# Adding up the squares of five norms on GpSimd instead of TensorE, in a two-layer decoder trunk on eight cores

## The chip, the cores and the metric

The kernel runs on the eight cores of one Trainium2 chip. Each core computes one of the eight batch rows by itself, with its own copy of the weights. The metric is the device time of the slowest core, in microseconds.

## The reference

Six sub-layers stand one behind the other. Each is a norm before, a function, a norm behind and a gated addition into x:

```python
def rmsnorm(x, g):
    y = xf * lax.rsqrt(jnp.mean(xf * xf, axis=-1, keepdims=True) + EPS)
    return (y * g.astype(F32)).astype(x.dtype)

def sublayer(x, fn, mod_k, g_pre, g_post, res_weight):
    shift, scale, gate = mod_k[:, 0, None, :], mod_k[:, 1, None, :], mod_k[:, 2, None, :]
    h = rmsnorm(x, g_pre) * (1.0 + scale) + shift
    y = rmsnorm(fn(h), g_post)
    return x + res_weight * gate * y

def swiglu(h, w_in, w_out):
    a, b = jnp.split(h @ w_in, 2, axis=-1)
    return (jax.nn.silu(a) * b) @ w_out
```

x is 2048 positions by 1024 channels for each of 8 batch rows. Sub-layers 0, 2, 3 and 5 are swiglu with a hidden width of 2816. Sub-layer 1 is a pooling mixer beside a spatial gating mixer. Sub-layer 4 is a state space mixer with a gated linear unit. shift, scale and gate come out of a product of silu(c) with `ada_w`.

## The kernel before

**Tiling.** Channels lie on the 128 partitions, so x is eight tiles k = 0 to 7 of 128 channels. The 2048 positions are two halves p = 0, 1 of 1024, and each of them two columns nn = 0, 1 of 512. A sub-layer s and a half p make a pair (s, p), and every stage works on a pair. Matmuls are 128x128 by 128x512 in bfloat16 with float32 results in PSUM, eight banks of 512 columns. The first product of a swiglu (`win`, L467) goes over m = 0 to 21; for each m and nn there are two tiles of eight matmuls, one for silu and one for the gate, in banks 0 to 3. ScalarE applies the silu (L1016), VectorE multiplies by the gate (L1386, from PSUM), and the second product (`wout`, L510) follows. The order of TensorE's stages is win(0,0), wout(0,0), win(0,1), wout(0,1), the first mixer, win(2,0), wout(2,0), win(2,1), wout(2,1), win(3,0) and so on.

**A norm in front (`PRES`).** For each nn, ScalarE squares the eight tiles of x into bfloat16 (`x_squares`, L1201), and TensorE adds them over channels by eight matmuls with a matrix of ones (`pre_sums`, L799) into bank 6 + nn. ScalarE makes the factor by Ln and Exp (`x_scale`, L1206 and L1209), VectorE multiplies x by it (`times_scale`, L1481), and ScalarE applies scale and shift (`scaled`, L1228). The squares pass through two slots of 1 KB a partition: from the third on a square waits for the sum two back. There are twelve such norms; the first, (0,0), is done while x is loaded.

**A norm behind (`JOINS`).** The squares of the result come from VectorE (L1399) or ScalarE. For the pairs in `CHAINED`, GpSimd adds up squares 0 to 6 in float32 (`add`, L2095) and TensorE sums two tiles, 6 and 7; for the others it sums eight. Then VectorE scales the result (L1457) and adds it into x (L1469) (`add_to_x`). The norm (s, p) of `JOINS` stands directly ahead of the next norm of `PRES`; ScalarE's squares wait for the additions into x.

**Where the norms of the change stand.** (0,1) is worked on during win(0,0), (1,0) during win(0,1), (2,1) during the later part of win(2,0), (3,0) during win(2,1), (3,1) during win(3,0). Their results are needed a stage later.

**Order.** Each engine is one in-order queue. Its order is written out by hand: `PLAN` is a string for each engine, in which a letter names a strand (for TensorE d dense, s small, x mixer, n the sums of `PRES`, p those of `JOINS`; for ScalarE e evictions; for VectorE g gates, m coefficients; for GpSimd r the issues of weight tiles, a the adds) and a number how many steps of it follow. A dense step of `win` is four matmuls. GpSimd issues the weight tiles into a ring of four slots (L2031); an issue waits until TensorE has used the slot. The coefficients (m) are products on VectorE with an accumulated result (L1561, in the opening L1547), each on a tile of `ada_w` that SyncE loads.

Of the kernel before, what the change touches and what calls it, by code (L numbers as in the profile page):

```python
# [83 lines left out]
class Sb:  # L84
# [18 lines left out]
d n16 d83 s8 d6 n d n s16 n2 d2 n d n s8 d n d n d6 s16 d3 s8 d8 s16 d4 s8 d9 s16 d3 s8 d9 s16 d5 s8 d8 s16 d3 s8 d9 s16 d5 s8 d7 s16 n2 d2 n d n d n  # L103
d n d2 n2 d110 p d3 p d6 p d3 p d16 n2 d2 n d n d n d2 n2 d2 n d n d n d3 n d3 n d7 n d4 n d3 n d n d122 x2 d s x2 d x20 d2 x4 d46 x6 d2 s x2 d s x2
d3 s d x2 d s d x2 d7 s d x2 s8 x4 d6 s d11 s d3 s8 d3 p d4 p d3 s5 d2 p s4 d2 s4 d4 s4 p d8 n d2 p d p d n p n d2 n d n d p n d n d2 n d p n d n d2 n
d p d2 n d2 p d3 n p4 n2 p2 n p2 d p d15 n d4 n2 d3 n2 d2 n d n d n d2 n2 d11 n2 d3 n2 d3 n d n d s d8 s d13 s4 d s4 d8 s d3 s5 d2 s4 d9 s d4 s5 d2 s4
d10 s d5 s5 d2 s4 d26 p d2 p d2 p d2 p d2 p d2 p d2 p d2 p d2 p d2 p d2 p d2 p d2 p d2 p d2 p d2 p d17 n d n d n d n d2 n2 d2 n d n d n d n d9 n2 d8 n
d4 n d2 n d n d125 p d2 p d7 p d3 p d16 n2 d2 n d n d n d2 n2 d2 n d2 n d n d6 n d3 n d7 n d3 n d n d3 n d210 p d2 p d7 p d3 p d16 n2 d2 n d n d n d2
n2 d2 n d n d n d6 n2 d8 n d3 n d2 n d n d214 p d2 p d7 p d3 p d16 n2 d2 n d n d n d2 n2 d2 n d n d n d6 n2 d8 n d2 n d n d2 n d68 s16 d3 s8 d2 s8 d11
s2 d3 s16 d9 s10 d2 s8 d10 s2 d4 s16 d9 s10 d2 s8 d10 s2 d7 s16 d6 s2 d s8 d s8 d10 s2 d15 s2 d74 p d2 p d5 p d3 p d3 n d n d n p2 d2 n d n d2 n d p n  # L110
d n d2 n p d2 n d8 p n d n d p d p d3 n d p n d2 n d n d p d9 p d7 p d p d2 p d p d5 p d2 p d2 n2 d2 n d n d6 n d n d2 n2 d2 n d n d13 n2 d2 n2 d2 n d
n d17 s16 d3 s8 d2 s8 d6 s2 d7 s16 d7 s10 d s8 d12 s2 d4 s16 d9 s2 d s8 d s8 d12 s2 d s16 d12 s2 d s8 d s8 d12 s2 d14 s2 d145 p d2 p d2 p d4 p d7 n2
d7 n2 d4 n d n d4 n d n d4 n2 d5 n d n d4 n d n d3 n d n d5 p d3 p d7 p d p d216 p d10 p d43 p d3 p d43 p2
""",
    "act": """
e n2 e3 n35 e4 s e s2 e s2 e9 s e n2 s2 n e n s n2 s n2 e n4 e s5 e2 s3 e s2 e2 s3 e s2 e2 s2 e s3 e2 s e s2 e s2 e s e s2 e s2 e s e s2 e s n2 s n2 e
n3 e n e n e n5 e n4 e n6 e17 n e n e n e n e n2 e n3 e n4 e n4 e n e2 n e n e n2 e n3 e n3 e n4 e n4 e n4 e26 x10 s x2 s2 x2 s9 e s5 e s17 e6 x2 s x
s x s e x s e x2 s x e x e s e x e s e2 s n5 e4 q2 e n q n e n2 e q n e n2 e q n e n4 e q e n e q e2 n q2 e q2 n2 q2 n q2 n2 q n12 e4 n9 e4 n2 e2 n2 e
n2 e n e n3 e n e4 n2 e2 n2 e s n e n s e s2 n s n e n11 e2 n s24 e2 s5 e s2 e3 s2 e3 s e s e3 s e s e38 n e n e n e n e n e n3 e n4 e n3 e n e n2 e2
n e n e n2 e n3 e n3 e n4 e n4 e n4 e21 n e n e n e n e n2 e n3 e n3 e n3 e n2 e n e2 n e n2 e n2 e n e n e n5 e n4 e n4 e n2 e41 n e n e n e n e n2 e  # L120
n3 e n4 e n3 e n2 e2 n e n2 e n2 e n e n e n5 e n4 e n4 e n2 e42 n e n e n e n e n2 e n3 e n4 e n3 e n2 e2 n e n3 e n e n e n3 e n4 e n4 e n4 e n e23
s2 e3 s2 e3 s2 e3 s e s e3 s e s e2 s2 e2 s2 e2 s2 e14 n5 e2 n2 q2 n2 e n q n2 e n q n2 e n e q n2 e q2 e n q n2 e n q n e n e q n e n e q2 n e q n2 q
n2 e n2 q n2 e n2 e q n7 e n3 e n e2 n e n e n2 e n3 e n e n2 e n e n e n e n e n2 e n8 e2 n3 e n4 e n e5 s2 e3 s2 e3 s e s e3 s2 e3 s2 e3 s e s e3 s2
e3 s e s e18 q e q e q e q e q e q e q e q e q e q e q e q e q e q e q e q n4 e n2 e n2 e n2 e n4 e2 n4 e n2 e n11 e n3 e n e n6 e n e n e n e49 n e n
e6 n e n e7 n2
# [103 lines left out]
def program(nc, known):  # L229
# [45 lines left out]
    with contextlib.ExitStack() as st:  # L275
# [169 lines left out]
        def acc_free(s, p, nn):  # L445

            if (s, p) == (5, 0):
                return vm, ("mod", 5, 23)
# [1965 lines left out]
```

## Time and profile before

| | |
|---|---|
| median of three runs | 2397.74 us (2395.42 to 2399.31) |
| profiled execution, span of its slowest core | 2401.4 us |
| spans of the eight cores | 2377.7 to 2401.4 us |
| busy: TensorE, VectorE, ScalarE, GpSimd | 96%, 54%, 41%, 14% |
| products with ones in front norms (L799) | 192 |
| adds on GpSimd (L2095) | 114 |

The profile is one execution on its slowest core, core 1. Its own time is its span; the other times are those of separate runs. Times in a timeline are the start in us from the beginning of the span and then the duration in us; what stands in brackets is the idle time of the engine before the instruction and what ended it. Matmuls are pipelined, so 0.38 us of one overlaps the next.

### The profile page before, as it was taken

How to read it: one execution, taken by the hardware profiler on the slowest of the kernel's cores; microseconds unless marked ns; L12 is line 12 of the kernel's file. 1: busy time of each engine (PE TensorE's matmuls, PEld its weight loads, DVE VectorE, ACT ScalarE, POOL GpSimd, SP SyncE). 2: the span in 40 equal slices, each digit the busy share in tenths (PEclk: the TensorE clock that was granted, in tenths of full speed). 3: DMA queues.
4: the chain of work that ended last, by engine and by line, in shares of the span. 5: the costliest groups of instructions: out<-in, count | busy, mean ns of one | idle time of the engine just before them, and what ended most of it. 6: DMA issues, size and time to landing. Idle time of an engine off the chain costs nothing.

```text
span 2401.4 us, 33920 instructions; the slowest of 8 cores (2377.7 to 2401.4 us)
## 1 busy us (share of the span) xinstructions
PE 2297.4 (96%) x11353; PEld 1053.3 (44%) x11353; DVE 1307.1 (54%) x2351; ACT 994.0 (41%) x1505; POOL 337.9 (14%) x469
## 2 busy tenths in 40 slices
PE   3899999999889999999999999999999999999997
PEld 0354444444334444444444444444443444444446
DVE  4687264337766452778273327376274971185215
ACT  4345154243882651641173127243286341354111
POOL 0000311022000004000400130001200001330112
PEclk9999999999899999999999999999999999999999
DMA  8967768755534567668756677877657766449532
GB/s 243 180 141 157 150 135 170 166 103 128 145 67 71 123 134 131 133 151 179 151 124 140 131 140 187 178 168 146 108 121 191 180 153 111 72 78 228 102 59 77
DMA packets 146986, 333.16 MB, mean 139 GB/s; under 512 B 54257, under 2 KB 61169, under 8 KB 146818
## 3 DMA queue, kind: packets, MB, share of 16 engines
q0 software_dynamic: 50544, 162.19, 42.5%
q1 hardware_dynamic: 96274, 168.81, 22.8%
q8 instruction: 96, 1.57, 0.3%
q14 instruction: 72, 0.59, 0.1%
HBM read 454.29 MB, written 40.40 MB: 206 GB/s over the span
## 4 chain that ended last, share of the span: by engine, by line
PE 81%; DVE 6%; DMA 4%; ACT 4%; issue 3%; SPq 1%; DVEq 0%; ACTq 0%; POOLq 0%
PE ps L467 44%; PE ps L510 20%; PE ps L530 3%; PE ps L716 2%; PE ps L662 2%; DVE xT_sb L1469 1%; PE ps L799 1%; PE ps L646 1%; PE ps L580 1%; DMA HB<-Cd_scr 1%; PE ps L592 1%; DMA xT_sb<-ada_r 1%; DMA xT_sb<-xT 1%; PE ps L485 1%; PE ps L568 1%
## 5 line engine op out<-in xcount | busy, mean ns | idle before, releaser
L467 PE MATMUL ps<-HA,ring 128*128 128x512 bf16 x2752 | 610.5, 380 | 2.9 <-ACT HA L1228 1.5
L467 PE MATMUL ps<-HB,ring 128*128 128x512 bf16 x2688 | 597.9, 381 | 5.3 <-ACT Ureg L1016 5.3
L510 PE MATMUL ps<-Ureg,ring 128*128 128x512 bf16 x2464 | 540.9, 379 | 1.5 <-DVE xT_sb L1412 1.4
L1386 DVE TENSOR_TENSOR Ureg<-ps,Ureg 128x512 bf16<-128x512 f32 x352 | 241.9, 689 | 437.6 <-PE ps L467 350.2
L1016 ACT ACTIVATE Ureg<-ps 128x512 bf16<-128x512 f32 x352 | 208.8, 596 | 559.0 <-PE ps L467 547.7
L467 PEld LDWEIGHTS ps<-HA,ring 128*128 128x128 bf16 x2752 | 267.4, 98 | 325.8 <-issue 9.8
L467 PEld LDWEIGHTS ps<-HB,ring 128*128 128x128 bf16 x2688 | 261.9, 98 | 321.5 <-issue 12.8
L510 PEld LDWEIGHTS ps<-Ureg,ring 128*128 128x128 bf16 x2464 | 240.4, 98 | 292.1 <-issue 3.4
L2031 POOL DMA_DIRECT2D ring<-win_r x176 | 93.7, 532 | 1187.0 <-PE ps L467 906.5
L1041 ACT ACTIVATE Yreg<-ps 128x512 f32<-128x512 f32 x112 | 66.8, 596 | 401.7 <-PE ps L510 401.5
L1399 DVE TENSOR_TENSOR sqt<-ps,Yreg 128x512 bf16<-128x512 f32 x98 | 67.6, 690 | 277.9 <-ACT Yreg L1041 274.4
L1561 DVE SCALAR_TENSOR_TENSOR ring<-ring,cond 128x1024 f32<-128x1024 f32 x128 | 158.0, 1234 | 39.9 <-DMA ring<-ada_r 39.8
L1201 ACT ACTIVATE rstd<-xT_sb 128x512 bf16<-128x512 f32 x176 | 106.7, 627 | 75.1 <-DVE xT_sb L1469 52.8
L2095 POOL TENSOR_TENSOR rstd<-rstd,sqt 128x512 f32<-128x512 f32 (+1 forms) x85 | 109.8, 1291 | 166.6 <-DVE sqt L1399 115.2
L1481 DVE TENSOR_TENSOR Yreg<-xT_sb,rstd 128x512 f32<-128x512 f32 x160 | 101.3, 686 | 44.2 <-ACT rstd L1209 43.8
L1457 DVE SCALAR_TENSOR_TENSOR Yreg<-Yreg,consts,rstd 128x512 f32<-128x512 f32 (+1 forms) x152 | 111.2, 731 | 13.7 <-ACT rstd L1241 13.7
L2031 POOL DMA_DIRECT2D ring<-wout_r x112 | 61.6, 550 | 369.7 <-PE ps L467 187.4
L1469 DVE TENSOR_TENSOR xT_sb<-xT_sb,Yreg 128x512 f32<-128x512 f32 (+1 forms) x152 | 101.8, 669 | 12.4 <-DVE Yreg L1457 1.0
L1016 ACT ACT_TABLE_LOAD x66 | 84.7, 1283 | 11.8 <-PE ps L467 9.3
L1578 DVE TENSOR_TENSOR xT_sb<-xT_sb 128x512 f32<-128x512 f32 (+3 forms) x112 | 83.3, 766 | 7.2 <-DVE xT_sb L1578 0.2
L1228 ACT ACTIVATE HA<-Yreg,consts 128x512 bf16<-128x512 f32 x80 | 59.6, 805 | 26.2 <-DVE consts L1554 19.0
L799 PE MATMUL ps<-rstd,consts 128*128 128x512 bf16 x176 | 63.8, 385 | 6.7 <-ACT rstd L1201 5.6
(225 smaller groups left out, 1968.9 us busy)
## 6 DMA issues: line engine op xcount, KB each, us to landing
ring<-win_r POOLq DMA_DIRECT2D x176, 512.0 KB, 6.5
ring<-ada_r SPq DMA_DIRECT2D x128, 512.0 KB, 4.6
ring<-wout_r POOLq DMA_DIRECT2D x112, 352.0 KB, 5.4
Xs_scr<-xT_sb SPq DMA_DIRECT2D x24, 512.0 KB, 8.6
xT_sb<-Xs_scr SPq DMA_DIRECT2D x24, 512.0 KB, 8.2
xT_sb<-xT SPq DMA_DIRECT2D x16, 512.0 KB, 11.9
xT_sb<-Rd_scr SPq DMA_DIRECT2D x16, 512.0 KB, 7.1
ring<-glu_r POOLq DMA_DIRECT2D x14, 512.0 KB, 5.3
```

Of the source, the lines that this page charges most:

```text
L467: i = e.matmul(PS(bank), rb(("win", s, p, m), k * 256 + which * 128), h_at(s, p, k, nn * 512), start=(k == 0), stop=(k == 7))
L510: i = e.matmul(PS(bank), rb(key, kk * 128), u_at(m, nn), start=(m == 0), stop=(m == NM - 1))
L799: e.matmul(PS(6 + nn), ones, pre_sq(s, p, nn, k), start=(k == 0), stop=(k == 7)).then_inc(*pre_sum((s, p, nn, k)))
L1016: e.activation(out=u_at(m, nn), in_=PS(bank), func=AF.Silu).then_inc(*ev(("u", s, p, m, nn)))
L1201: e.activation(out=pre_sq(s, p, nn, k), in_=x_in(s, p, k, nn), func=AF.Square).then_inc(*an(("q", s, p, nn, k)))
L1386: e.tensor_tensor(out=u_at(m, nn), in0=PS(bank), in1=u_at(m, nn), op=ALU.mult).then_inc(*gt(("gate", s, p, m, nn)))
L1457: e.scalar_tensor_tensor(out=y, in0=y, scalar=coefc(s, k), in1=r, op0=ALU.mult, op1=ALU.mult).then_inc(*vn(("py", s, p, nn, k)))
L1469: e.tensor_tensor(out=x, in0=x, in1=y, op=ALU.add).then_inc(*vn(("px", s, p, nn, k)))
L1481: e.tensor_tensor(out=t_at(s, p, k, nn), in0=x_in(s, p, k, nn), in1=pre_r(nn), op=ALU.mult).then_inc(*vn(("t", s, p, nn, k)))
L1561: e.scalar_tensor_tensor(out=mod_slot, in0=mod_slot, scalar=1.0, in1=COND.b(0, [[1, 1024]]), op0=ALU.mult, op1=ALU.mult, accum_out=modc(s, ...
L2031: e.dma_start(out=R.b(SLOT[key] * 4096, [[1, 1408 if key[0] == "wout" else 2048]]), in_=source(key)).then_inc(*ring[SLOT[key]](key))
L2095: e.tensor_tensor(out=q if j == 6 else acc, in0=acc, in1=q, op=ALU.add).then_inc(*ga(("add", s, p, nn, j)))
```

## The change

Five of the eleven later norms in front are put into a new set:

```diff
+PRE_CHAINED = {(0, 1), (1, 0), (2, 1), (3, 0), (3, 1)}
+        pre_acc = lambda nn: RS.f(0 if nn else 4096, [[1, 512]])
```

In them the square of tile 0 goes in float32 into a 2 KB accumulator, GpSimd adds squares 1 to 6 to it, the last of these adds writes bfloat16 into the slot, and TensorE sums only tiles 6 and 7:

```diff
             def pre_sums(s, p, nn, ks=range(8)):
+                first = 6 if (s, p) in PRE_CHAINED else 0
                 for k in ks:
-                    if k == 0:
+                    if k < first:
+                        continue
+                    if k == first:
                         for event in bank_done(s, p, nn):
                             w.wait_ge(*event)
-                    w.wait_ge(an, ("q", s, p, nn, k))
-                    e.matmul(PS(6 + nn), ones, pre_sq(s, p, nn, k), start=(k == 0), stop=(k == 7)).then_inc(*pre_sum((s, p, nn, k)))
+                    w.wait_ge(*((ga, ("pre", s, p, nn, k)) if first and k == 6 else (an, ("q", s, p, nn, k))))
+                    e.matmul(PS(6 + nn), ones, pre_sq(s, p, nn, k), start=(k == first), stop=(k == 7)).then_inc(*pre_sum((s, p, nn, k)))
                     yield
```

```diff
+            def pre_adds(s, p):
+                for nn in range(2):
+                    for k in range(1, 7):
+                        w.wait_ge(an, ("q", s, p, nn, k))
+                        w.wait_ge(*((ga, ("pre", s, p, nn, k - 1)) if k > 1 else (an, ("q", s, p, nn, 0))))
+                        q = pre_sq(s, p, nn, k)
+                        e.tensor_tensor(out=q if k == 6 else pre_acc(nn), in0=pre_acc(nn), in1=q, op=ALU.add).then_inc(*ga(("pre", s, p, nn, k)))
+                        yield
+
             def adds():
-                for s, p in JOINS:
+                yield from pre_adds(0, 1)
+                for (s, p), nxt in zip(JOINS, PRES[2:] + [None]):
...
+                    if nxt in PRE_CHAINED:
+                        yield from pre_adds(*nxt)
```

The squares wait for the slots by the adds instead of by the sums; in a second half the first three wait for what frees the accumulator and for the sums of the first half:

```diff
+                    chained = (s, p) in PRE_CHAINED
+                    if chained and k >= 3:
+                        w.wait_ge(ga, ("pre", s, p, nn, k - 2))
+                    elif chained and nn:
+                        if k:
+                            w.wait_ge(pre_sum, (s, p, 0, 8 - k))
+                        elif s:
+                            w.wait_ge(vn, ("py", s - 1, p, 0, 7))
+                        else:
+                            w.wait_ge(ev, "cond silu")
...
-                    e.activation(out=pre_sq(s, p, nn, k), in_=x_in(s, p, k, nn), func=AF.Square).then_inc(*an(("q", s, p, nn, k)))
+                    e.activation(out=pre_acc(nn) if chained and k == 0 else pre_sq(s, p, nn, k), in_=x_in(s, p, k, nn), func=AF.Square).then_inc(*an(("q", s, p, nn, k)))
```

The accumulators share room with factors of other norms, so `acc_free` now gives a list with one more event: a norm behind that follows also waits for the last add of the second half.

`PLAN` is written anew for four engines; SyncE's stays. On TensorE 60 n steps go (192 to 132) and on GpSimd 60 a steps come (114 to 174). The last two sums of each half stand after the same dense step as the eighth did before, or a step or so ahead of it, in (1,0), (3,0) and (3,1); in (2,1) those of the second half stand three steps later than the eighth did; in (0,1) the first half's stand eight steps after the place where its first sum stood, and those of the second half three steps after the place of its eighth. On ScalarE 22 of 479 n steps stand elsewhere against the evictions, each by one or two. On VectorE 25 of 596 n steps do, 11 of them in the opening, where the start of the string was and is:

```diff
-m n m n m2 n m n m3 n m2 n m3 n m n m n m3 n m3 n m n5 g4 s2 g2 s9 g s18 g s4 g s11 g s11 g s21 g s6 g s4 g s4 g s m s2 g s6 g s6 g s5 g s m s4 g s5 g
+m n2 m n5 m n3 m2 n2 m17 n4 g4 s2 g2 s9 g s18 g s4 g s11 g s11 g s21 g s6 g s4 g s4 g s m s2 g s6 g s6 g s5 g s m s4 g s5 g s4 g s5 m g s4 g s4 g s2 m
```

On GpSimd the a steps of the new adds stand between issues of weight tiles, for (1,0) in the order tile, two adds, tile, four adds, tile, three adds, tile, one add, tile, two adds. TensorE's s and p steps (the small setup, the state space mixer, the norms behind) move by single steps in places.

## Rows read from the trace of the kernel before

**Rows 1.** The page: busy time of each engine, and TensorE's row of slices.
```profile
PE 2297.4 (96%) x11353; PEld 1053.3 (44%) x11353; DVE 1307.1 (54%) x2351; ACT 994.0 (41%) x1505; POOL 337.9 (14%) x469
...
PE   3899999999889999999999999999999999999997
```

**Rows 2.** Spans and granted clock of the cores: slowest and fastest.
```profile
core 1: 2401.4 us, clock 0.988
core 2: 2377.7 us, clock 0.993
```

**Rows 3.** TensorE's waits: line, releaser, us in total, times, longest.
```profile
PE ps L736 <- ACT HA L1228: 26.4, 9, 18.9
```

**Rows 4.** Timeline of the opening: start us, duration us, engine, line, what.
```profile
42.50 0.69 DVE L1481 TENSOR_TENSOR Yreg<-xT_sb,rstd 128x512 f32<-128x512 f32 x1
...
55.62 1.05 POOL L2031 DMA_DIRECT2D ring<-win_r  x2 [33.32 <-DMA Ureg<-ada_r]
...
59.92 0.16 DVE L1554 SCALAR_TENSOR_TENSOR consts<-consts 128x1 f32<-128x1 f32 x1
60.00 3.09 DVE L1481 TENSOR_TENSOR Yreg<-xT_sb,rstd 128x512 f32<-128x512 f32 x5
```

**Rows 5.** Timeline of norm (0,1), first half.
```profile
116.94 1.15 ACT L1201 ACTIVATE rstd<-xT_sb 128x512 bf16<-128x512 f32 x2 [2.64 <-DMA xT_sb<-xT]
...
117.72 0.59 PE L799 MATMUL ps<-rstd,consts 128*128 128x512 bf16 x1 [4.48 <-ACT rstd L1201]
...
118.52 1.00 ACT L1320 ACTIVATE HB<-ps 128x1024 bf16<-128x1024 bf16 x1
...
129.49 1.89 PE L467 MATMUL ps<-HA,ring 128*128 128x512 bf16 x8
```

**Rows 6.** Timelines of norm (1,0), first half: ScalarE, then TensorE.
```profile
334.07 1.14 ACT L1201 ACTIVATE rstd<-xT_sb 128x512 bf16<-128x512 f32 x2
...
335.21 0.59 PE L799 MATMUL ps<-rstd,consts 128*128 128x512 bf16 x2
...
341.47 0.59 PE L799 MATMUL ps<-rstd,consts 128*128 128x512 bf16 x2
```

**Rows 7.** Windows: length, busy us of engines; (0,1), then VectorE in four norms.
```profile
116.00:131.00 15.00, 13.28 (x80) 6.93 (x81) 7.42 (x14) 9.94 (x17) 0.00 (x0) 0.77 0.44 112
...
sum 143.00, DVE 132.40; mean DVE 33.10
```

**Rows 8.** Timeline: a GpSimd add with VectorE idle.
```profile
258.27 1.15 POOL L2095 TENSOR_TENSOR rstd<-rstd,sqt 128x512 f32<-128x512 f32 x1 [4.27 <-DVE sqt L1399]
```

**Rows 9.** Timelines of places where GpSimd's adds and VectorE meet.
```profile
276.07 1.93 POOL L2095 TENSOR_TENSOR rstd<-rstd,sqt 128x512 f32<-128x512 f32 x1 [3.04 <-DVE sqt L1399]
...
277.59 0.69 DVE L1399 TENSOR_TENSOR sqt<-ps,Yreg 128x512 bf16<-128x512 f32 x1 [0.60 <-ACT Yreg L1041]
...
2110.49 1.10 DVE L1469 TENSOR_TENSOR xT_sb<-xT_sb 128x512 f32<-128x512 f32 x1
...
2112.33 1.53 POOL L2095 TENSOR_TENSOR ring<-ring,sqt 128x512 f32<-128x512 f32 x1 [3.35 <-DVE sqt L1399]
2112.94 1.86 DVE L1469 TENSOR_TENSOR xT_sb<-xT_sb 128x512 f32<-128x512 f32 x1
...
2121.48 0.73 DVE L1457 SCALAR_TENSOR_TENSOR xT_sb<-xT_sb,consts,rstd 128x512 f32<-128x512 f32 x1
...
2123.03 1.74 POOL L2095 TENSOR_TENSOR ring<-ring,sqt 128x512 f32<-128x512 f32 x1 [3.87 <-DVE sqt L1399]
...
2123.72 1.59 DVE L1457 SCALAR_TENSOR_TENSOR xT_sb<-xT_sb,consts,rstd 128x512 f32<-128x512 f32 x1
```

**Rows 10.** Windows: the stretch behind a wait of TensorE (clock: third last).
```profile
1597.00:1600.00 3.00, 3.00 (x22) 1.25 (x22) 1.22 (x3) 1.57 (x2) 0.00 (x0) 0.55 0.01 4
```

**Rows 11.** Timelines: last squares and sums of (1,0), then of (3,1).
```profile
362.09 0.63 ACT L1201 ACTIVATE rstd<-xT_sb 128x512 bf16<-128x512 f32 x1
363.55 0.63 ACT L1201 ACTIVATE rstd<-xT_sb 128x512 bf16<-128x512 f32 x1 [0.83 <-DVE xT_sb L1469]
...
364.13 0.38 PE L799 MATMUL ps<-rstd,consts 128*128 128x512 bf16 x1
...
365.21 0.38 PE L799 MATMUL ps<-rstd,consts 128*128 128x512 bf16 x1
...
1248.90 0.63 ACT L1201 ACTIVATE rstd<-xT_sb 128x512 bf16<-128x512 f32 x1 [0.34 <-PE ps L799]
...
1249.67 0.38 PE L799 MATMUL ps<-rstd,consts 128*128 128x512 bf16 x1
```

More of the change, by code:

```diff
@@ L107 @@
[L107 to L110, printed above, removed]
@@ L111 @@
[L111 to L113 removed]
+d n16 d83 s8 d7 s16 d3 s8 d4 n2 d4 s16 d3 s8 d8 s16 d4 s8 d9 s16 d3 s8 d9 s16 d5 s8 d8 s16 d3 s8 d9 s16 d5 s8 d7 s16 d10 n2 d107 p d3 p d6 p d3 p d22
@@ L114 @@
+p d8 p d43 p d3 p d43 p2
 """,
     "act": """
[L116 to L118 removed]
@@ new lines @@
+m g3 m g2 s12 m s9 g s2 m s3 g s3 m s9 g s m g s9 g m g s9 g s2 m g s6 n s n s n4 m n17 m n12 m n5 m2 n8 s16 n6 s n3 s n2 s n2 s n2 s n2 s n2 s n2 s
+n2 s n2 s n2 s n2 s n2 s n9 s14 n12 s2 g5 s4 g s6 g s3 g s4 g s6 g s4 g s g s6 g s5 g s3 g s3 g s4 g6 m4 g n3 g n2 m n g n4 g n2 g m n3 g n5 g m n4 g
+n3 g m n m n g n5 g n m n2 g n3 g m g n5 g n2 m g n g2 m g2 m g2 m g2 m g2 m g2 m g2 m g2 m g2 m g2 m g3 m g n3 g n2 m n g n4 g n4 g n3 m g m n4 g n3
+m g n4 g n4 m g n3 g n4 g m n g m g n3 g n3 g n m n g2 m g s13 g s13 g s9 g m s4 g s12 g s3 m s m s g s9 g s4 m s g s6 g s6 g s2 g m s4 g s6 g m s g
@@ L147 @@
+r a2 r a2 r a2 r a2 r a r2 a r a r a r a r a r a r a r a r32 a r a r a r a r a14
 """,
@@ L447, in acc_free @@
             if (s, p) == (5, 0):
-                return vm, ("mod", 5, 23)
-            if (s, p) == (0, 0):
-                return ev, "cond silu"
-            s0, p0 = JOINS[JOINS.index((s, p)) - 1]
-            return vn, ("py", s0, p0, nn, 7)
+                return [(vm, ("mod", 5, 23))]
+            i = JOINS.index((s, p))
+            out = [(vn, ("py",) + JOINS[i - 1] + (nn, 7)) if i else (ev, "cond silu")]
+            if nn == 0 and PRES[i + 1] in PRE_CHAINED:
+                out.append((ga, ("pre",) + PRES[i + 1] + (1, 6)))
+            return out
         def tensor(e):
@@ L1181, in squares @@
                         w.wait_ge(gt, ("yg", 1, j, nn))
-                        w.wait_ge(*(slot_free(4, 1, nn, j) if j else acc_free(4, 1, nn)))
+                        for event in [slot_free(4, 1, nn, j)] if j else acc_free(4, 1, nn):
+                            w.wait_ge(*event)
                         e.activation(out=sq_at(4, 1, nn, j) if j else acc_at(4, 1, nn), in_=y_at(4, 1, j, nn), func=AF.Square).then_inc(*q_act(("sq", 4, 1, nn, j)))
@@ L1191, in x_squares @@
                         w.wait_ge(vn, ("px", s - 1, p, 1 if (s, p) == (5, 1) else nn, k))
-                    if (s, p) == (5, 1) and k:
+                    chained = (s, p) in PRE_CHAINED
[8 more added lines that the diff above has]
+                            w.wait_ge(ev, "cond silu")
+                    elif (s, p) == (5, 1) and k:
                         w.wait_ge(pre_sum, (s, p, nn, k - 1))
-                    elif s != 5 and (s, p) != (0, 0) and k >= 2 or (s, p) == (5, 0) and k >= 2:
+                    elif not chained and s != 5 and (s, p) != (0, 0) and k >= 2 or (s, p) == (5, 0) and k >= 2:
                         w.wait_ge(pre_sum, (s, p, nn, k - 2))
@@ L1236, in y_scale @@
                 elif (s, p) not in CHAINED:
-                    w.wait_ge(*acc_free(s, p, nn))
+                    for event in acc_free(s, p, nn):
+                        w.wait_ge(*event)
                 e.activation(out=r, in_=PS(4 + nn if bank is None else bank, 0, [[1, n]]), func=AF.Ln, bias=EPS).then_inc(*an(("pln", s, p, nn)))
@@ L1397, in wout @@
                         w.wait_ge(ev, ("y", s, p, nn, j))
-                        w.wait_ge(*(slot_free(s, p, nn, j) if j else acc_free(s, p, nn)))
+                        for event in [slot_free(s, p, nn, j)] if j else acc_free(s, p, nn):
+                            w.wait_ge(*event)
                         e.tensor_tensor(out=sq_at(s, p, nn, j) if j else acc_at(s, p, nn), in0=PS(wout_bank(s, p, j, nn)), in1=y_at(s, p, j, nn), op=ALU.mult).then_inc(*gt(("sq", s, p, nn, j)))
```

57 lines of the change are left out of this document (30 added, 27 removed).

## The prediction, made before the changed kernel ran

> **What bounds the kernel now.** I read the page first: TensorE is busy 2297.4 of 2401.4 us, its row of slices is nearly all nines, VectorE stands at 54% and GpSimd at 14% [rows 1]. So a matmul taken out shortens the kernel by its own time, as long as TensorE does not then wait where it stood. The view of all cores comes next: core 1 sets the time, the least loaded one ends 24 us earlier [rows 2]. TensorE's waits say where it idles now: the longest is in the opening, 26.4 us on the first scaled inputs [rows 3]. Last, the timelines and windows around the norms that change. There the reader is to see a thing that the page hides: VectorE, at 54% over the kernel, is busy 132.4 of 143.0 us in the four stretches of the norms (1,0), (2,1), (3,0) and (3,1) [rows 7].
>
> The span stands 3.7 us above the median of 2397.74; every sum below is made against 2401.4 and then lowered by 3.7.
>
> **What leaves TensorE.** Ten halves of norms lose six of eight products with the ones matrix: 60 matmuls. From the sum that starts at 335.21 to the pair at 341.47 lie 29 matmuls, so one takes 0.216 us [rows 6]; 60 x 0.216 = 13.0 us. TensorE works without a gap there, so all of it is gain if nothing waits.
>
> **What comes to GpSimd.** 60 adds. An add of this shape takes 1.15 us when alone [rows 8]; with about 0.05 us of handing over, a chain of six takes 7.2 us. Each needs the sum before it, and from the fourth square on ScalarE waits for the add two back. So the sixth result of a half is there 7.2 us after the second square at the earliest. In (1,0) the second square ends at 335.21 (334.07 + 1.14, two squares): the chain ends at 342.4. TensorE comes to that sum after the same dense work as before, where the sums of squares 5 and 6 stood at 341.47, less five sums: 340.4 [rows 6]. It waits 2.0 us where it saves 1.3 us. GpSimd's queue also issues the weight tiles; they wait behind adds by a few us, with a ring of four tiles in hand, each good for 32 matmuls, 6.9 us, so I cost that at nothing (with the cover gone it would cost the lateness itself, up to 7 us once a norm).
>
> **What the adds do to VectorE.** This term decides. At 2110.49 an addition into x takes 1.10 us; the one at 2112.94, issued in the middle of a GpSimd add, takes 1.86, 0.76 more. A scaled product takes 0.73 us at 2121.48 and 1.59 at 2123.72, again behind a GpSimd add: 0.86 more. Both have two SBUF inputs, as everything in a norm has on VectorE except the gates. The add in turn takes 1.53 and 1.74 us, and 1.93 at 276.07, while the PSUM-reading product at 277.59 keeps its usual 0.69 beside it [rows 9]. So the two engines take turns, whole instruction by whole instruction. By this a chain of six takes some 10 us and not 7.2, and each add puts VectorE back by 0.76 to 0.86 us; I take 0.8. Lower bound 0 (adds that fall beside gates or in idle moments), upper bound 1.05 (an add's whole turn).
> The Trainium skill, "SBUF — State Buffer", section "Who interferes with whom", says the same as a rule: a VectorE instruction with two SBUF inputs and a GpSimd instruction that reads SBUF exclude each other for a whole instruction, and a VectorE instruction with at most one SBUF input does not. These rows agree. By the rule the sum is the one below; without it, it is the first rival's.
>
> **A saturated norm, worked out.** Twelve adds x 0.8 = 9.6 us more for VectorE in a norm that has 143.0 - 132.4 = 10.6 us of idle time in four, 2.65 each [rows 7]. The additions into x then come 6.95 us late at the end; the last square hangs on the last of them, and TensorE's last sum on that square. Before, this sum started 1.03 us after its square in (1,0) and 0.14 in (3,1) [rows 11]: 0.6 in the mean is the slack. The turns put the last sum after the same dense step as before in (1,0), (3,0) and (3,1), and three steps of four matmuls (2.6 us) later in (2,1). So TensorE is 6.35 us later per norm, its saved matmuls already counted: they only make it arrive earlier at the wait. Four norms: 25.4 - 2.6 = 22.8 us.
> After a gap of this size the clock is lower: behind a wait of TensorE for a transfer at 1597, 3 us ran at a granted clock of 0.55, so mostly at the lower level of 1.2 GHz: 1.35 us lost [rows 10]. Once a norm (the clock in the middle of a norm is hidden by VectorE, which is late anyway): 5.4 us.
>
> **Norm (0,1).** Its x comes by DMA; ScalarE gets it at 116.94 and TensorE's 4.48 us gap ends at 117.72 [rows 5]. VectorE is busy 7.4 of 15 us there [rows 7], so I use the chain at its own pace. TensorE now has two steps and both pieces of the small setup ahead of the sum, but ScalarE is still stuck behind x, and the setup's transposes with it (its copy ends at 119.5): about 1 us idle there. Six adds from 118.1, held once by the evictions between the squares, end near 126.4, so the sums are through at 126.9 with eight steps done. Before, six steps were done at 129.49, eight at 131.2. Gain 4.3, less one spell at the lower clock (1.35): 2.95. The second half saves 1.3 us, but its last sum and the table load behind it stand 2.6 us later before two evictions; I give back 1.0 (0 to 2.6). Together -3.3 us.
>
> **The opening, which the turns change too.** VectorE now does the scaling of x (L1481) early, while it waits for ada tiles, instead of between the coefficient products from 42.50 on. Seven of these, 0.6 us each, stood before the last coefficient, ready at 60.08 (59.92 + 0.16). The last ada tile had landed by 55.62, where GpSimd is released by it [rows 4]; then one product of 1.15 us and the small ones end near 57.1. The four remaining ones take 2.4 us where five took 3.0. Gain 3.5 us (0 if the weight tile issued at 55.62 is late, at most 4.2). The other moved steps are single places; I cost them at nothing, 2 us either way.
>
> **The sum.** 22.8 + 5.4 - 3.3 - 3.5 = +21.4 us: 2422.8, that is 2419 against the median. With x us for VectorE per add it is 48x - 17: 0.5 gives +7, 1.05 gives +33, break-even is at 0.35.
>
> **Rivals.** First, on the other side: adds and VectorE do not delay each other in these norms (the adds fall beside gates, or whatever stood behind 2110 to 2124 was the strided x there). Then a norm costs only its chain: 2.0 us in the first half of (1,0); in the second the square of tile 6 ends at 362.72, its add at 363.9, TensorE comes at 364.13 - 2.4 + 2.0 = 363.7: 0.2 [rows 11]. 2.2 us given back in each of four norms: -13.0 + 8.8 - 3.5 - 0.3 = -8.0: 2390. It decides if an add costs VectorE under 0.35 us. For it: VectorE is idle 7% of these stretches, and gates need no second SBUF input. Against: the neighbours of a gate are two-input operations everywhere.
> Second, the change does what it says: the squares come so early that the chain is hidden. -13.0 - 3.5 - 0.3 = -17: 2381. Against it: the places of the last sums have hardly moved.
> Third, more is late than I count: both halves' waits bring their own slow spell, weight tiles queue behind adds, gates come late. Twice the clock term and 2 to 4 us more a norm: +35 to +45: 2433 to 2443.
>
> **How the numbers follow.** Main case 0.60, with 2405 to 2431 as its own range (0.5 to 1.05 us per add); its edge near no change (0.3 to 0.4 us per add) 0.08; first rival 0.15; second 0.07; third 0.10. Faster by over 0.2% (about what a measurement of this kernel can tell from no change): 0.22. Within 0.2%: 0.09. Slower: 0.69. The range leaves out the fastest and slowest ends: 2385 to 2438.
>
> **What the profile after would show.** L799 with 132 matmuls in place of 192. POOL adds near 1.7 us in the four norms; VectorE's L1457, L1469 and L1481 at 1.5 us where an add runs. TensorE waiting at the sums of 6 and 7, released by GpSimd in first halves and by ScalarE's squares in second ones, some 10 us a norm, with dips of the clock behind. VectorE idle almost nowhere in these norms. The opening's last L736 about 3.5 us earlier. I am wrong if adds of 1.15 us stand there and no L799 waits, or if VectorE catches up in moments that I took for busy.

## The result and the profile after: 1.7% slower

The changed kernel takes 2438.41 us, median of four runs (2432.98 to 2451.53), beside 2396.58 us for the kernel before on the same chip (2393.20 to 2399.31). The ratio is 1.0170, 95% interval 1.0136 to 1.0204: some 41 us slower, where I forecast 21. It is 0.4 us above the upper end of my whole range (2385 to 2438) and clear of the main case's own (2405 to 2431). It falls among the times of the third rival ("more is late", 2433 to 2443), in part for a reason that this rival did not have, as the last steps below show. Ratios here and below leave out runs in which one die was slowed.

The page of the changed kernel, core 0, answers to [rows 1]: busy time, TensorE's slices, and from the costliest groups the adds that are new.
```profile
PE 2292.7 (94%) x11293; PEld 1048.5 (43%) x11293; DVE 1343.3 (55%) x2351; ACT 987.5 (41%) x1503; POOL 421.5 (17%) x529
...
PE   4899999999889999999989999999998999999998
...
L2123 POOL TENSOR_TENSOR rstd<-rstd 128x512 f32<-128x512 f32 (+1 forms) x60 | 83.1, 1386 | 91.7 <-ACT rstd L1218 86.4
```
Sixty matmuls are gone, as the diff says, but TensorE's busy time fell by 4.7 us and not by 13. VectorE has as many instructions as before (2351) and is busy 36.2 us longer. The 60 adds take 1.386 us each, not the 1.15 of an undisturbed one [rows 8].

The spans of all cores, answering to [rows 2]: every core is slower, so it is no matter of one.
```profile
core 0: 2431.9 us, clock 0.984
...
core 6: 2407.2 us, clock 0.984
```

TensorE's waits (core 0; line, releaser, us in total, times, longest), answering to [rows 3]. L805 is the sum of squares (L799 before), L470 a product with win (L467), L739 the opening (L736).
```profile
PE ps L805 <- POOL rstd L2123: 25.9, 8, 5.6
PE ps L739 <- ACT HA L1245: 20.3, 4, 16.9
PE ps L470 <- DVE Ureg L1404: 18.8, 8, 10.9
```
The opening's wait fell from 26.4 to 20.3 us, as forecast. The first row is the wait at the sums that I forecast. The third row is one that I did not forecast: 10.9 of its 18.8 us are a single stop.

**Where the time went.** To place it I took the start of the same matmul in both traces, on the six cores whose records are complete, and the median over them. Such a figure compares one traced execution with one; it places a loss, and the ratios tell the whole time. The changed kernel leaves the opening 4.1 us earlier (62.2 in place of 66.3 us). At the first product of tile 10 of the first layer's win, behind norm (0,1), it is 1.3 us later (139.2 in place of 137.8), where I had it 6.8 us earlier. The stages of the four later norms grow by 11.8, 5.3, 9.3 and 9.9 us, 36.3 in all; I had 28.2. All the rest together gives 4.8 us back. The median core's end is 32.8 us later.

The four stages in windows, core 0 of the changed kernel (length, then busy us and instructions of PE, PEld, DVE, ACT, POOL, then TensorE's granted clock, DMA share, GB/s).
```profile
338.67:385.81 47.14, 37.82 (x157) 15.73 (x156) 42.68 (x56) 22.50 (x35) 18.35 (x17) 0.89 0.45 98
840.38:887.24 46.86, 41.17 (x182) 17.94 (x180) 43.30 (x58) 25.71 (x38) 20.70 (x17) 0.96 0.53 120
1003.79:1053.59 49.80, 40.16 (x173) 17.04 (x172) 40.92 (x53) 26.11 (x38) 19.14 (x17) 0.93 0.47 108
1246.11:1294.52 48.41, 39.57 (x174) 16.83 (x172) 42.59 (x53) 26.49 (x39) 20.51 (x18) 0.96 0.51 109
sum 192.21, PE 158.72 PEld 67.54 DVE 169.49 ACT 100.81 POOL 78.69; mean PE 39.68 PEld 16.89 DVE 42.37 ACT 25.20 POOL 19.67
```
The same four stretches of work in the kernel before, core 1.
```profile
334.35:370.61 36.26, 36.26 (x169) 16.45 (x168) 32.43 (x53) 22.41 (x34) 2.63 (x5) 1.00 0.57 127
...
sum 157.44, PE 157.31 PEld 70.87 DVE 135.43 ACT 103.39 POOL 10.56; mean PE 39.33 PEld 17.72 DVE 33.86 ACT 25.85 POOL 2.64
```
Three things are to be read here. VectorE does 220 instructions in both and needs 34.1 us more for them: 0.71 us for each of the 48 adds. TensorE is idle 192.21 - 158.72 = 33.5 us, where it was idle 0.1. And its busy time rose by 1.4 us although 45 matmuls (9.7 us) left it: 11.1 us went into matmuls that took longer, with the granted clock at 0.89 to 0.96 over each stretch where it was 1.00. How much of that is the clock's is worked out further below.

How one such wait comes about: norm (1,0), first half, core 0, in the order VectorE, ScalarE, GpSimd, TensorE. It answers to [rows 6].
```profile
341.08 1.46 DVE L1488 TENSOR_TENSOR xT_sb<-xT_sb,Yreg 128x512 f32<-128x512 f32 x1
342.47 1.79 DVE L1476 SCALAR_TENSOR_TENSOR Yreg<-Yreg,consts,rstd 128x512 f32<-128x512 f32 x1
344.18 2.17 DVE L1580 SCALAR_TENSOR_TENSOR ring<-ring,cond 128x1024 f32<-128x1024 f32 x1
...
346.28 0.68 DVE L1404 TENSOR_TENSOR Ureg<-ps,Ureg 128x512 bf16<-128x512 f32 x1
346.88 1.02 DVE L1488 TENSOR_TENSOR xT_sb<-xT_sb,Yreg 128x512 f32<-128x512 f32 x1
...
348.34 0.63 ACT L1218 ACTIVATE rstd<-xT_sb 128x512 bf16<-128x512 f32 x1 [3.92 <-DVE xT_sb L1488]
...
342.53 4.83 POOL L2123 TENSOR_TENSOR rstd<-rstd 128x512 f32<-128x512 f32 x3
349.17 1.21 POOL L2123 TENSOR_TENSOR rstd<-rstd 128x512 bf16<-128x512 f32 x1 [1.81 <-ACT rstd L1218]
...
350.52 0.59 PE L805 MATMUL ps<-rstd,consts 128*128 128x512 bf16 x1 [5.65 <-POOL rstd L2123]
```
Beside the adds VectorE's operations with two SBUF inputs take 1.46, 1.79 and 2.17 us, where the same ones take 0.69, 0.75 and 1.22 in the kernel before; the gate between them (L1404, one input in PSUM) keeps its 0.68. GpSimd itself is through with five adds at 347.36 and then stands: the square of tile 6 has waited 3.92 us for VectorE's addition into x. So GpSimd is named at TensorE's stop of 5.65 us, but it was VectorE, put back by GpSimd's own adds, that set the time.

The stop at 84 us, core 0: two of SyncE's parameter transfers (256 KB each), GpSimd's ring tiles 4 and 5, ScalarE, TensorE.
```profile
64.26 0.46 SPq L2250 DMA_DIRECT2D HB<-bre_r  x1
64.77 0.43 SPq L2250 DMA_DIRECT2D HB<-bim_r  x1
...
63.47 1.06 POOL L2050 DMA_DIRECT2D ring<-win_r  x2 [6.16 <-PE ps L739]
...
81.42 1.28 ACT L1316 ACT_TABLE_LOAD   x1 [14.37 <-DMA HB<-bim_r]
...
84.16 13.12 PE L470 MATMUL ps<-HA,ring 128*128 128x512 bf16 x52 [10.90 <-DVE Ureg L1404]
```
And the kernel before, core 1.
```profile
67.23 0.43 SPq L2219 DMA_DIRECT2D HB<-bim_r  x1
...
68.45 1.06 POOL L2031 DMA_DIRECT2D ring<-win_r  x2 [11.24 <-PE ps L736]
...
72.98 1.28 ACT L1298 ACT_TABLE_LOAD   x1 [4.00 <-DMA HB<-bim_r]
...
76.56 13.66 PE L467 MATMUL ps<-HA,ring 128*128 128x512 bf16 x62 [1.32 <-ACT Ureg L1016]
```
Before, the parameter bim_r was issued 1.2 us ahead of the two weight tiles and was there 5.8 us later. Now the earlier end of the opening frees the ring earlier, the two tiles of 512 KB are issued in the middle of the parameters, and bim_r needs 16.7 us. ScalarE has its Exp (L1316) ahead of the evictions, these wait, VectorE's gates wait for them, and TensorE for the gates.

This stop is no new thing: it comes more often. It is over 5 us on seven of the eight cores of the changed kernel and on two of the kernel before (9.6 us on core 4, 6.7 on core 3). Core 1, shown above, is one of the others. Core 3 of the kernel before:
```profile
80.10 10.11 PE L467 MATMUL ps<-HA,ring 128*128 128x512 bf16 x38 [6.72 <-ACT Ureg L1016]
```

### The profile page after: what moved, and what is told of

Its sections match the earlier page's. It is cut to its first block, busy times and chain, and to the rows that moved or that the text cites. A ratio compares the mean times of both kernels' runs of the same rounds, so it can differ in the third digit from the quotient of the medians.

```text
span 2431.9 us, 33900 instructions; the slowest of 8 cores (2407.2 to 2431.9 us)
## 1 busy us (share of the span) xinstructions
PE 2292.7 (94%) x11293; PEld 1048.5 (43%) x11293; DVE 1343.3 (55%) x2351; ACT 987.5 (41%) x1503; POOL 421.5 (17%) x529
## 4 chain that ended last, share of the span: by engine, by line
PE 75%; DVE 9%; ACT 5%; issue 5%; DMA 4%; SPq 2%; POOL 1%; DVEq 0%; ACTq 0%; POOLq 0%
PE ps L470 39%; PE ps L513 20%; PE ps L533 3%; PE ps L719 2%; DVE xT_sb L1488 2%; DVE Yreg L1476 2%; PE ps L665 2%; DVE Yreg L1500 1%; PE ps L649 1%; PE ps L583 1%; DMA Ureg<-ada_r 1%; PE ps L488 1%; PE ps L595 1%; POOL rstd L2123 1%; SPq L2272 1%
## 5 line engine op out<-in xcount | busy, mean ns | idle before, releaser
L470 PE MATMUL ps<-HA,ring 128*128 128x512 bf16 x2752 | 611.6, 381 | 16.6 <-DVE Ureg L1404 12.8
L470 PE MATMUL ps<-HB,ring 128*128 128x512 bf16 x2688 | 597.9, 383 | 8.1 <-DVE Ureg L1404 5.9
L1404 DVE TENSOR_TENSOR Ureg<-ps,Ureg 128x512 bf16<-128x512 f32 x352 | 241.2, 687 | 419.2 <-PE ps L470 343.9
L470 PEld LDWEIGHTS ps<-HA,ring 128*128 128x128 bf16 x2752 | 267.6, 98 | 343.1 <-issue 31.2
L470 PEld LDWEIGHTS ps<-HB,ring 128*128 128x128 bf16 x2688 | 262.3, 99 | 328.4 <-issue 23.8
L1218 ACT ACTIVATE rstd<-xT_sb 128x512 bf16<-128x512 f32 (+1 forms) x176 | 107.0, 626 | 123.9 <-DVE xT_sb L1488 95.3
L1476 DVE SCALAR_TENSOR_TENSOR Yreg<-Yreg,consts,rstd 128x512 f32<-128x512 f32 (+1 forms) x152 | 124.3, 818 | 13.5 <-ACT rstd L1259 13.5
L1500 DVE TENSOR_TENSOR Yreg<-xT_sb,rstd 128x512 f32<-128x512 f32 x160 | 106.4, 720 | 41.1 <-ACT rstd L1226 41.1
L1488 DVE TENSOR_TENSOR xT_sb<-xT_sb,Yreg 128x512 f32<-128x512 f32 (+1 forms) x152 | 113.3, 745 | 12.6 <-DVE Yreg L1476 1.5
L2123 POOL TENSOR_TENSOR rstd<-rstd 128x512 f32<-128x512 f32 (+1 forms) x60 | 83.1, 1386 | 91.7 <-ACT rstd L1218 86.4
L1597 DVE TENSOR_TENSOR Yreg<-Yreg 128x256 f32<-128x256 f32 (+4 forms) x156 | 60.5, 423 | 24.7 <-ACT Yreg L1316 18.0
```

The lines of the kernel that those rows point to most:

```text
L470: i = e.matmul(PS(bank), rb(("win", s, p, m), k * 256 + which * 128), h_at(s, p, k, nn * 512), start=(k == 0), stop=(k == 7))
L1404: e.tensor_tensor(out=u_at(m, nn), in0=PS(bank), in1=u_at(m, nn), op=ALU.mult).then_inc(*gt(("gate", s, p, m, nn)))
L1476: e.scalar_tensor_tensor(out=y, in0=y, scalar=coefc(s, k), in1=r, op0=ALU.mult, op1=ALU.mult).then_inc(*vn(("py", s, p, nn, k)))
L1488: e.tensor_tensor(out=x, in0=x, in1=y, op=ALU.add).then_inc(*vn(("px", s, p, nn, k)))
L1500: e.tensor_tensor(out=t_at(s, p, k, nn), in0=x_in(s, p, k, nn), in1=pre_r(nn), op=ALU.mult).then_inc(*vn(("t", s, p, nn, k)))
L1597: e.tensor_tensor(out=o, in0=a, in1=b, op=op).then_inc(*vs(event))
```

## The experiments

All were timed in five rounds. Ratios are against the kernel before on the same chip, with 95% intervals; "stage" figures are differences of medians over cores, as above.

**The opening.** opening_turns is the kernel before with two orders of the changed one:
```diff
 "act": -e n2 e3 n35 e4 s e s2 e s2 e9
        +n2 e4 n35 e5 s3 e s2 e9
 "dve": -m n m n m2 n m n m3 n m2 n m3 n m n m n m3 n m3 n m n5 g4
        +m n2 m n5 m n3 m2 n2 m17 n4 g4
```


> The kernel before with only the first orders of ScalarE and VectorE (up to the opening's last eviction) taken from the changed kernel; no square and no add is moved. Theory: the opening ends about 4 us earlier, GpSimd then issues ring tiles 4 and 5 about 4 us earlier, amid SyncE's parameter loads, the last parameters land at about 81 in place of 73 us, and ScalarE's parameter Exp, in order ahead of the evictions, holds TensorE for 9 to 11 us at about 84 us where it stood 1.5 to 2 us: the gain is given back and more, +2 to +6 us against the kernel before. Rival (my prediction's step on the opening): the 3.5 us saved stay saved, -3.5 us, and the late parameters belong to the moved squares.


Ratio 0.9990 (0.9956 to 1.0025). The opening ends 2.6 us earlier, the stop is over 5 us on six of eight cores, and at tile 10 the kernel is 4.1 us later than before. Core 5:
```profile
77.72 1.28 ACT L1298 ACT_TABLE_LOAD   x1 [15.09 <-DMA HB<-bim_r]
...
80.46 16.85 PE L467 MATMUL ps<-HA,ring 128*128 128x512 bf16 x67 [11.62 <-DVE Ureg L1386]
```
No square of the five norms is moved in this kernel, so the new turns of the opening alone make the stop common. The +2 to +6 us that I expected are not confirmed by the timing, which can't be told from no change; the loss is there at its place in the trace.

opening_back is the reverse, the changed kernel with the two old orders.


> The changed kernel with the first orders of ScalarE and VectorE put back as before; all squares and adds stay moved. Theory: the opening ends at about 66 us again and the stop of 10 us at 84 us shrinks to 1.5 to 2 us, so that it comes out 2 to 6 us below the changed kernel and still some 28 to 32 us above the kernel before. Rival: the stop comes from the moved squares of norm (0,1) and stays; then it is 3.5 us above the changed kernel.


Ratio 1.0131 (1.0105 to 1.0156). The stop is 1.90 us on core 1 and over 5 us on one core only. At tile 10 the kernel is 3.6 us earlier than the kernel before, and 0.9 of that is the opening's, so norm (0,1) brings 2.7 where 3.3 was forecast. It is 4.9 us earlier than the changed one: the theory.

opening_held cures the cause in the small kernel, opening_held_again times it once more beside held_only, the kernel before with the wait alone, and after_held puts it into the changed kernel:
```diff
                 if i >= NRING:
                     w.wait_ge(mm, consumed(RING[i - NRING]))
+                    if i == NRING:
+                        w.wait_ge(l_s5p, "s5p")
```


> opening_turns with one wait more: GpSimd issues ring tile 4 only when all parameters of the S5 mixer are in. Theory: the parameters land as early as before or earlier, the 10 us stop is gone, and what the new opening saves stays: -3 to -5 us against the kernel before. Rival: ring tile 4, now 3 to 6 us later, is needed at once and TensorE stands there instead: 0 to +3 us.


Ratio 0.9984 (0.9965 to 1.0003). Core 2 shows parameters and tiles in the old order and the long stop gone:
```profile
68.27 1.28 ACT L1298 ACT_TABLE_LOAD   x1 [4.90 <-DMA HB<-bim_r]
...
68.74 1.59 POOL L2033 DMA_DIRECT2D ring<-win_r  x3 [13.75 <-DMA HB<-bim_r]
...
71.02 26.27 PE L467 MATMUL ps<-HA,ring 128*128 128x512 bf16 x121 [1.43 <-DVE Ureg L1386]
```
The time can't be told from no change. At tile 10 the kernel is 6.2 us earlier than before, 10.3 earlier than opening_turns, by one wait.


> The same kernel as opening_held, timed anew beside held_only to narrow its interval. Theory: the -4 to -6 us of the first run are real, and it ends 2 to 5 us below held_only. Rival: the new turns of the opening add nothing to the hold alone.


Ratio 0.9975 (0.9955 to 0.9994), 5.7 us earlier at tile 10.


> The kernel before with that wait alone, no turn changed. Theory: the parameters land earlier than its ring tiles 4 and 5, the stop of 1.5 to 2 us at 75 us shrinks: -1 to -3 us. Rival: nothing, as the ring tiles are late now: -0.5 to +2 us.


Ratio 0.9987 (0.9963 to 1.0010), 1.1 us later at tile 10: the rival. By the median core the wait is worth nothing without the new turns, and these nothing without the wait.


> The changed kernel with one wait more: GpSimd issues ring tile 4 only when the parameters of the S5 mixer are in. Theory: the stop of about 10 us at 84 us goes, and nothing else changes: 7 to 11 us less than the changed kernel, still 22 to 28 us above the kernel before. Rival: the time comes back at a later wait for a transfer, 0 to 3 us less than the changed kernel.


Ratio 1.0114 (1.0088 to 1.0139). At tile 10 it is 5.1 us earlier than before, 6.4 earlier than the changed kernel, just under the 7 to 11 that I expected. The traced execution loses this again: by the median core it ends 37.9 us behind the kernel before, the changed one 32.8.

The stop on all cores says it most plainly. With the old turns and no wait (the kernel before, opening_back, only_01, idle_adds) it is over 5 us on 9 of 32 cores. With the new turns and no wait (the changed kernel, opening_turns and the three variants below that alter the adds) it is on 34 of 40. With the wait, whatever the turns (opening_held twice, held_only, after_held, held_01), it is on none of 40, the longest being 3.6 us. So the new turns make a stop common that a core could already meet, and the wait in GpSimd's queue takes it away.

**The four norms.** tiny_adds, fill_once and memset_adds keep the changed kernel's orders and waits and change what GpSimd does in a step of the chain. Their sums are incomplete.
```diff
+                        if (s, p) != (0, 1):       # q and acc: 8 columns
+                            for i in range(2):     # memset_adds; fill_once: 1; tiny_adds: none
+                                e.memset(RS.f((0 if nn else 4096) + 32, [[1, 504]]), 1.0)...
+                                w.wait_ge(ga, ("set", s, p, nn, k, i))
                         e.tensor_tensor(out=q if k == 6 else acc, in0=acc, in1=q, op=ALU.add)...
```


> The changed kernel with every add of the four later norms cut to 8 of 512 columns (the sums then hold the last square and partial ones only); same order, same waits, same count of instructions. Theory: with the length of the add gone, both its hold on VectorE and the chain are gone, and each of the four norms ends 1 to 3 us earlier than before the change: 35 to 45 us less than the changed kernel, the rest of its loss being the stop of 10 us in the opening. Rival: part of the loss is the count of semaphore steps or the new turns themselves, which stay: 0 to 20 us less than the changed kernel.


Ratio 0.9966 (0.9945 to 0.9986). The four stages change by +0.3, -2.6, +0.5 and +0.1 us: the loss is gone. The gain comes in full in (2,1) alone; elsewhere TensorE still reaches a sum before its add is through, as in (1,0) and (3,0) on core 6:
```profile
346.86 0.38 PE L805 MATMUL ps<-rstd,consts 128*128 128x512 bf16 x1 [1.56 <-POOL rstd L2126]
...
1014.10 0.38 PE L805 MATMUL ps<-rstd,consts 128*128 128x512 bf16 x1 [2.11 <-POOL rstd L2126]
1014.32 4.44 PE L470 MATMUL ps<-HA,ring 128*128 128x512 bf16 x12
```
So even adds of almost no length bring only 2 of the 10 us that four norms' products cost, in these orders.


> The changed kernel with every add of the four later norms replaced by two fills of 504 float32 columns with a constant and an add of 8 columns, one after the other: GpSimd is as long at work but reads almost nothing from SBUF. Theory (it is the traffic of GpSimd's two reads and a write with VectorE's own that stretches both): VectorE's operations keep their lengths, only the chain of GpSimd stays: 15 to 30 us less than the changed kernel. Rival (the chain's length alone makes the loss): within 5 us of the changed kernel. If fills hold VectorE up as adds do, it comes out there too, and the lengths of VectorE's operations beside them tell the two apart.


Ratio 1.0086 (1.0062 to 1.0110). The four stages: +8.0, +3.4, +8.3, +8.1. This kernel tells less than I wanted, as a step with two fills took about 2 us, longer than a disturbed add. But it shows that the chain alone, if long enough, costs nearly as much: 27.8 us in the four stages, where the changed kernel loses 36.3. Its windows, core 6:
```profile
sum 185.33, PE 157.25 PEld 68.56 DVE 135.06 ACT 101.58 POOL 82.44; mean PE 39.31 PEld 17.14 DVE 33.77 ACT 25.39 POOL 20.61
```
GpSimd is busy 82 us of it, VectorE's 135.06 us are those of before. So the fills show no hold on VectorE.


> The changed kernel with every add of the four later norms replaced by one fill of 504 float32 columns and an add of 8 columns. By the kernel with two fills a step of the chain then takes 0.52 + 0.15 + 0.44 us, about the 1.15 us that a full add takes alone, and VectorE's operations keep their lengths beside fills. It is the chain at the length my prediction reckoned with, without the mutual delay. Theory (the large loss comes from adds and VectorE holding each other up, the two-fill kernel lost by its steps of about 2 us): each of the four norms changes by -2 to +2 us against the kernel before, about 30 us less than the changed kernel. Rival (a chain of six dependent adds costs 8 us a norm whatever it does to VectorE): the four norms still cost 20 us or more.


Ratio 1.0004 (0.9985 to 1.0023). This is the clean one. The four stages: +1.5, -1.0, +1.1, +1.0 us. Core 3, a step of the chain, TensorE's stop in the first half of (1,0), and the windows:
```profile
346.89 0.52 POOL L2128 MEMSET rstd<- 128x504 f32 x1
347.55 0.43 POOL L2130 TENSOR_TENSOR rstd<-rstd 128x8 f32<-128x8 f32 x1
348.10 0.52 POOL L2128 MEMSET rstd<- 128x504 f32 x1
...
350.56 0.38 PE L805 MATMUL ps<-rstd,consts 128*128 128x512 bf16 x1 [2.55 <-POOL rstd L2130]
...
sum 159.83, PE 149.60 PEld 66.64 DVE 133.09 ACT 100.82 POOL 57.28; mean PE 37.40 PEld 16.66 DVE 33.27 ACT 25.21 POOL 14.32
```
A step takes 348.10 - 346.89 = 1.21 us, the undisturbed add of [rows 8] with its handing over. The chain then costs TensorE 2.55 us where I had 2.0, and a norm little more than nothing. So a chain of six steps of this length is not the loss; some 34 of the 36 us (36.3 less the 2.6 here) need the hold that adds and VectorE have on each other. It makes VectorE late and the adds themselves longer. How the loss divides between the two is not shown: memset_adds says that a longer chain costs much by itself, idle_adds, next, that a late VectorE does.

idle_adds is the other half: the kernel before, TensorE sums all eight squares, and GpSimd adds for nobody.
```diff
+            def idle_adds(s, p):                    # in (1,0), (2,1), (3,0), (3,1); nn = 0, 1; k = 1 to 5
+                w.wait_ge(an, ("q", s, p, nn, k))
+                e.tensor_tensor(out=r, in0=r, in1=CST.b(o_ones, [[0, 4], [1, 128]]), op=ALU.add)...
```


> The kernel before, its squares summed by TensorE as before, and beside that ten GpSimd adds of no use in each of the four later norms (1,0), (2,1), (3,0) and (3,1): float32 512 + bfloat16 512 per partition, one after the square k of the norm's halves each, k = 1 to 5, into float32 space that is free then. TensorE waits for none of them; ScalarE's Ln of the first half waits for the fifth, a step with slack. Theory (GpSimd's add and VectorE's operations hold each other up): each norm grows by ten times 0.8 us less the slack of 2.65 + 0.6 us, some 4 to 6 us, +16 to +24 us in all against the kernel before. Rival (the cost of the changed kernel is its own chain, squares waiting for adds and sums for adds): 0 to +3 us in all.


Ratio 1.0127 (1.0091 to 1.0163). The four stages: +5.8, +6.8, +6.3, +7.7, 26.6 us in all for 40 adds, a little over the upper end of what I expected. Windows and waits of core 0:
```profile
1002.49:1048.48 45.99, 40.85 (x186) 17.69 (x185) 39.75 (x53) 26.27 (x38) 16.32 (x15) 1.00 0.56 116
...
sum 183.39, PE 161.99 PEld 69.52 DVE 163.98 ACT 103.47 POOL 67.99; mean PE 40.50 PEld 17.38 DVE 40.99 ACT 25.87 POOL 17.00
...
PE ps L801 <- ACT rstd L1204: 4.3, 6, 1.6
```
VectorE: 163.98 - 135.43 = 28.6 us more, 0.71 per add, as in the changed kernel. TensorE's idle time comes in stops of at most 2.1 us at the sums, and the granted clock of this core stays at 1.00 in each of the four windows.

**Norm (0,1).** only_01 is the changed code with `PRE_CHAINED = {(0, 1)}` and the orders of before elsewhere; held_01 adds the opening's turns and the wait.


> The changed code with norm (0,1) alone added up on GpSimd, all orders but those of TensorE and GpSimd up to that norm as before. Its squares have tens of us of slack and its adds meet few of VectorE's operations. Theory: twelve products fewer (2.6 us at full clock) and a join of x whose stop of 4.5 us shrinks: -1 to -4 us. Rival: the earlier end is taken back at the next wait for a transfer, or TensorE's empty turns drop its clock: -0.5 to +2 us.


Ratio 1.0005 (0.9979 to 1.0031). It is 3.1 us earlier at tile 10 and 2.6 at the median core's end, too little for the timing to show.


> only_01 and opening_held in one: norm (0,1) alone added up on GpSimd, the new orders of the opening, ring tile 4 issued behind the S5 parameters. Theory: the gains of both add up, the opening's 4 to 6 us and norm (0,1)'s 2 to 3 us, -5 to -9 us against the kernel before, the best of all. Rival: the earlier end of one is swallowed by the same later wait as the other's: -2 to -4 us.


Ratio 0.9987 (0.9967 to 1.0007), 5.3 us earlier at tile 10. The gains don't add up (6.2 for opening_held alone), and it isn't the best: the rival. Why norm (0,1) brings nothing beside the held opening stays open.

The best version that leaves out no part of the computation is opening_held, the only one whose interval (in its second timing) excludes no change: about 5 us below the kernel before by both timings. It is 8 us earlier at norm (2,1) in that second run's trace and loses that again by the median in the mixer behind norm (3,1). Some cores wait there, as on core 5; others, such as core 7, don't:
```profile
PE ps L935 <- DMA HB<-Bd_scr: 7.9, 2, 5.3
```
The kernel before has such waits too (up to 4.7 us on core 1), the changed one at most 2.1 us in this stage: it takes 368 to 371 us on all cores, against 367 to 379. That a transfer is late there when the kernel comes early is read from traces alone.

## Why the prediction was wrong in size, step by step

**"What leaves TensorE"**: right. 132 sums remain. The saving in TensorE's own time shows in fill_once, 149.60 us in place of 157.31 in the four norms. That is 7.7 us for 44 matmuls (9.5 us at 0.216), as its stops lengthen a few of the others.

**"What comes to GpSimd"**: right. The undisturbed chain costs 2.55 us in the first half of (1,0) (2.0 forecast), and no product of the four norms waits for a weight tile.

**"What the adds do to VectorE"**: right in mechanism and nearly in size, 0.71 us per add for 0.8, by the changed kernel and by idle_adds alike. The rows told it in advance. The adds themselves grow less than forecast: 1.42 us in the mean of the four norms, and not 1.7. The first rival, that they don't delay each other, is out.

**"A saturated norm, worked out"**: the sum of the idle time was right, and that is in part luck. My 22.8 us of net lateness with the 48 saved matmuls (10.4 us) means 33.2 us of new idle time; 33.4 came on core 0. The parts differ: VectorE's lateness is smaller, and the adds' chain on top of it makes that up, as at the stop of 5.65 us, where both are in series. Second halves wait for GpSimd as well (3.45 us in (1,0), 4.56 in (3,0)), and in (3,1) for VectorE's gates (2.57 and 1.94 us), not for ScalarE as I said.

**The clock, inside that step**: mis-sized. I had one spell per norm, 5.4 us. The windows show 11.1 us of longer matmul time; core 0 of idle_adds, at full clock, shows 4.0 us of that kind (161.99 - 157.31 less three matmuls), since a matmul behind a stop isn't overlapped. So some 7 us are the clock's on core 0, and 11 at most: 38 matmuls take 0.43 us there instead of 0.216, which makes 8.1. They stand in five spells at the lower level, two in (1,0) and one in each of the others. The other five complete cores have five to seven spells, so the third rival, with one for each of the eight halves, is half right. My rule that a gap of this size brings the lower clock does not hold for every stop. In (3,0), core 0, the first stop left it high and the second did not:
```profile
1014.17 0.38 PE L805 MATMUL ps<-rstd,consts 128*128 128x512 bf16 x1 [3.31 <-POOL rstd L2123]
...
1015.46 11.66 PE L470 MATMUL ps<-HA,ring 128*128 128x512 bf16 x52
...
1042.29 0.58 PE L805 MATMUL ps<-rstd,consts 128*128 128x512 bf16 x1 [4.56 <-POOL rstd L2123]
1042.67 4.82 PE L470 MATMUL ps<-HA,ring 128*128 128x512 bf16 x12
```
On cores 5 and 7 the same stop of 3.31 us has a slow spell behind it, and so has the stop of 2.11 us in tiny_adds (12 matmuls in 4.44 us). What decides it stays open.

**"Norm (0,1)"**: right. 2.7 us by opening_back, 3.1 by only_01, 3.3 forecast.

**"The opening, which the turns change too"**: this step failed. Its first sentence held (4.1 us for 3.5), but I ended the count where the opening ends. I costed the other moved steps at nothing and never asked what an earlier end triggers: GpSimd's next weight tiles, issued among SyncE's parameters. At tile 10 that turned -3.5 into +4.1 in opening_turns, 7.6 us. The trace of the kernel before had both queues: the tiles issued at 55.62 are in [rows 4], the next two, at 68.45, are those shown above.

Sum on the median core: +8.1 us behind norm (0,1), +8.1 in the four norms, -4.8 elsewhere makes 32.8 for 21.4. The -4.8 consist mainly of 4.4 us between norms (1,0) and (2,1). Kernels that move no square have most of it too (3.8 in opening_held, 3.0 in held_only), so it is hardly the change's; its cause is open. The timed loss of 41 us on the slowest core is 8 more than the median core's and not resolved further: the profiled run shows 30.5 by its slowest cores. One piece can be seen there: core 0 of the changed kernel waits 5.1 us at 1883 for a transfer of the state space mixer, the others up to 3.2 us, and no core of the kernel before waits for this transfer there:
```profile
PE ps L941 <- DMA xT_sb<-Ud_scr: 5.1, 1, 5.1
```

**The third rival** came nearest with its time and is half right in what it says. By its terms the four norms cost 42 to 50 us (22.8 + 10.8 + 8 to 16); they cost 36.3. The loss in the opening, which it did not have, makes up the difference.

## What to carry to other kernels

Work moved off the bound engine onto an idle one is free only if the idle one does not hold up a third that is nearly full: find each operation's inputs and look in the trace for places where both engines already meet. Read VectorE's share in the stretch that changes, not on the page (54% there, 93% here). And where a stage ends earlier, list the transfers that its end triggers and what they will be issued among; one wait in the right queue was worth 6 to 10 us at tile 10 where they mostly collided, and nothing by the median core where they mostly did not.

## What the runs showed of the hardware

- A GpSimd add over 128x512, two inputs in SBUF, lengthens VectorE's work by 0.71 us in the mean of these four stretches, whether or not anyone needs its result; a GpSimd fill of 128x504 float32 (0.52 us) lengthens it by nothing that shows: 96 of them left VectorE's 220 operations at 135.06 us.
- A VectorE operation over 1024 columns with two SBUF inputs goes from 1.22 to 2.17 us beside an add; one with an input in PSUM keeps 0.68.
- Two weight tiles of 512 KB, issued on GpSimd's queue among parameter transfers of 256 KB on SyncE's, took one of these from 5.8 to 16.7 us.
- The length of TensorE's stop alone did not tell whether its clock fell behind it. A stop of 3.31 us was followed by full clock on core 0 and by matmuls of 0.43 us on cores 5 and 7; one of 2.11 us in tiny_adds was followed by slow ones. Core 0 of idle_adds had 21.4 us of idle time in four stretches, in stops of at most 2.1 us, at a granted clock of 1.00, while cores 1, 3, 5 and 6 had a slow spell behind their stops of 2.04 and 1.77 us.
